# Expert rows kept in one of six buffers, a thirteenth expert slot, and half of each pair's feature transposes on VectorE

## Chip, core and metric

The kernel runs on one core of a Trainium2 chip. The metric is the device time of one execution in microseconds, as the median of several runs.

## What is computed

One decoder layer for 512 prompt tokens and 32 sample tokens of 1024 features: a token mixer (retention and block-sparse attention), a LayerNorm, then a mixture of 32 experts of which every token uses two, and a second LayerNorm. The change lies in the last two steps and in what leads to them:

```python
x = layer_norm(ALPHA * x + y, ln1_g, ln1_b)
x = layer_norm(ALPHA * x + hier_moe(x, ...), ln2_g, ln2_b)
# hier_moe: t is (tokens, 1024); combine holds two nonzero weights per token
hid = silu(einsum('td,edf->tef', t, w_eg)) * einsum('td,edf->tef', t, w_eu)
out = einsum('tef,efd->td', hid * combine[:, :, None], w_ed)
...
```

An expert has a hidden width of 128; its gate and up weights are 1 MB together, its down weights 0.5 MB.

## The kernel before

The kernel is written engine by engine: each engine has its own program, run in the order in which it stands, and engines wait for each other by semaphores. The order around the change is thus written out by hand; no scheduler changes it.

Tokens are in five tiles of rows (`TT`, four of 128 and one of 32 sample rows). After the mixer TensorE makes the output projection tile by tile, VectorE adds the residual and does the first LayerNorm, and the rows (x1) go to HBM as `x1_d`. `turn_x1` transposes a tile for the router, and `router` makes its logits. VectorE then picks two experts for each token and gives every choice a slot: the experts go in 16 pairs, and a pair has 128 slots, 64 for each expert. One-hot matmuls turn this into two index lists, `idx_i` (which token stands in which slot) and `row_i` (where its result is stored). `stay_active` issues matmuls whose results nobody reads.

The expert stage runs over 16 pairs (`PAIRS`), with two buffers (`u`) for what lies between engines:

- POOL gathers the 128 token rows of pair n with an indirect DMA into `xg[n % 4]`, and stores result rows to `rows_d` with another (`send_rows`).
- TensorE turns the rows into features by eight 128 x 128 transposes (`turn_tokens`), makes gate and up for both experts over eight blocks of 128 features (`gate_up`, the loop over k), transposes the hidden rows (`turn_hidden`) and makes the down product (`down`). Its order for pair n: `gate_up(n)`, `turn_tokens(n + 1)`, `down(n - 1)`, `turn_hidden(n)`.
- ScalarE applies SiLU to the gate (`silu`) and copies the transposes out of PSUM (`copy_tokens`, `copy_hidden`).
- VectorE multiplies SiLU and up (`hidden`), and copies the rows of the pair before out of PSUM into `yo` (`expert_rows`), once the store that used that half of `yo` has landed.
- SP loads weights into 12 slots (`SLOTS`): all 12 ahead of the stage, the other 20 as slots come free. Its queue holds the loads in that order, and behind them a load of three tiles of x1.

After the last pair SP loads all result rows back, TensorE sums for each token the rows of its two choices, with weights in diagonal matrices (`dg`, `stack_s`) on top of x1 scaled by `scaled_x1`, and the second LayerNorm ends the kernel, tile by tile in the order 4, 0, 1, 2, 3.

## Time and profile before

| | us |
|---|---|
| three runs | 627.67, 630.2, 631.42 |
| median | 630.2 |
| profiled execution | 626.45 |
| its span | 624.3 |
| TensorE busy | 601.8 (96%) |
| VectorE busy | 299.8 (48%) |
| ScalarE busy | 146.2 (23%) |
| POOL busy | 69.6 (11%) |
| expert stage, first gate and up matmul to last down matmul | about 487 to 593 |

The span goes from the first to the last instruction of the profiled execution; the run's time is 2.15 us longer. The busy share is an average over stages: VectorE, which splits weights in the long projection stage, does little in the expert stage.

### The profile page before, as it was taken

How to read it: one execution, taken by the hardware profiler on the slowest of the kernel's cores; microseconds unless marked ns; L12 is line 12 of the kernel's file. 1: busy time of each engine (PE TensorE's matmuls, PEld its weight loads, DVE VectorE, ACT ScalarE, POOL GpSimd, SP SyncE). 2: the span in 40 equal slices, each digit the busy share in tenths (PEclk: the TensorE clock that was granted, in tenths of full speed). 3: DMA queues.
4: the chain of work that ended last, by engine and by line, in shares of the span. 5: the costliest groups of instructions: out<-in, count | busy, mean ns of one | idle time of the engine just before them, and what ended most of it. 6: DMA issues, size and time to landing. Idle time of an engine off the chain costs nothing. (4 is left out here: it accounts for less than half of the span.)

```text
span 624.3 us, 10486 instructions
## 1 busy us (share of the span) xinstructions
PE 601.8 (96%) x4239; PEld 487.9 (78%) x4239; DVE 299.8 (48%) x589; ACT 146.2 (23%) x300; POOL 69.6 (11%) x74
## 2 busy tenths in 40 slices
PE   8999999999999999999999999999988999999974
PEld 7999777689997676999999999888868655555431
DVE  6434452544328888624355444565468122222237
ACT  4001011210026748500011122131020322222122
POOL 0001400300013000000000000000002233231115
PEclk9999999999999999999999999999988999999998
DMA  9635221235604858122433412199488899999665
GB/s 350 237 101 162 72 73 67 72 139 193 216 9 123 233 145 261 55 83 68 168 108 131 133 37 102 56 400 414 152 319 319 283 406 417 418 413 417 277 247 221
DMA packets 46239, 126.38 MB, mean 202 GB/s; under 512 B 6162, under 2 KB 19602, under 8 KB 41970
## 3 DMA queue, kind: packets, MB, share of 16 engines
q1 hardware_dynamic: 40240, 113.96, 50.0%
q0 software_dynamic: 4608, 8.92, 4.0%
q10 hardware_dynamic: 1346, 2.86, 1.2%
q8 instruction: 32, 0.52, 0.3%
q14 instruction: 13, 0.11, 0.1%
HBM read 115.96 MB, written 17.43 MB: 214 GB/s over the span
## 5 line engine op out<-in xcount | busy, mean ns | idle before, releaser
L750 PE MATMUL ps<-xa_hi,w_hi 128*128 128x272 f32 x496 | 143.8, 290 | 0.0
L752 PE MATMUL ps<-xa_hi,w_lo 128*128 128x272 f32 x496 | 143.1, 289 | 0.0
L751 PE MATMUL ps<-xa_lo,w_hi 128*128 128x272 f32 x496 | 142.8, 288 | 0.0
L1636 DVE CAST w_hi<-w_ring 128x1024 fp32r<-128x1024 f32 x49 | 35.1, 716 | 135.7 <-PE ps L752 65.3
L750 PEld LDWEIGHTS ps<-xa_hi,w_hi 128*128 128x128 f32 x496 | 93.5, 188 | 1.2 <-issue 1.0
L751 PEld LDWEIGHTS ps<-xa_lo,w_hi 128*128 128x128 f32 x496 | 93.4, 188 | 0.0
L752 PEld LDWEIGHTS ps<-xa_hi,w_lo 128*128 128x128 f32 x496 | 93.3, 188 | 0.0
L1638 DVE TENSOR_TENSOR w_lo<-w_ring,w_hi 128x1024 fp32r<-128x1024 f32 x49 | 61.7, 1259 | 1.7
L1180 PE MATMUL ps<-arena,work 128*64 128x256 f32 x416 | 51.2, 382 | 0.0
L1575 POOL DMA_INDIRECT work<-x_rows,idx_i x12 | 12.3, 1026 | 306.1 <-DVE idx_i L2046 279.6
L1180 PEld LDWEIGHTS ps<-arena,work 128*64 128x64 f32 x416 | 30.8, 137 | 13.7 <-ACT work L1463 0.3
L839 PE MATMUL ps<-w_hi,xa_hi 128*128 128x512 f32 x96 | 38.6, 402 | 0.0
L840 PE MATMUL ps<-w_lo,xa_hi 128*128 128x512 f32 x96 | 38.0, 395 | 0.0
L841 PE MATMUL ps<-w_hi,xa_lo 128*128 128x512 f32 x96 | 37.9, 394 | 0.0
L2089 DVE COPY work<-ps 128x512 f32<-128x512 f32 x31 | 20.0, 686 | 35.8 <-PE ps L1195 33.5
L1402 ACT ACTIVATE scratch<-ps,bm 128x544 f32<-128x544 f32 x16 | 11.5, 716 | 109.5 <-PE ps L752 109.5
L1050 PE MATMUL ps<-o_parts,w_hi 128*128 128x272 f32 x128 | 36.9, 288 | 0.0
L1049 PE MATMUL ps<-o_parts,w_hi 128*128 128x272 f32 x128 | 36.9, 288 | 0.0
L1051 PE MATMUL ps<-o_parts,w_lo 128*128 128x272 f32 x128 | 36.9, 288 | 0.0
L2083 DVE TENSOR_TENSOR work<-work,ps 128x128 f32<-128x128 f32 x16 | 4.6, 287 | 49.3 <-ACT work L1468 49.3
L1195 PE MATMUL ps<-arena,work 128*64 128x512 f32 x104 | 27.1, 604 | 0.4 <-ACT work L1472 0.4
L745 PEld LDWEIGHTS ps<-cst,work 128*128 128x128 f32 x112 | 12.4, 140 | 17.1 <-issue 17.1
(313 smaller groups left out, 985.9 us busy)
## 6 DMA issues: line engine op xcount, KB each, us to landing
w_ring<-w_tiles SPq DMA_DIRECT2D x52, 512.0 KB, 3.6
arena<-experts SPq DMA_DIRECT2D x26, 1024.0 KB, 15.0
arena<-experts SPq DMA_DIRECT2D x26, 512.0 KB, 17.8
arena<-kT_pool SPq DMA_DIRECT2D x16, 256.0 KB, 3.3
out<-arena SPq DMA_DIRECT2D x4, 1024.0 KB, 6.3
arena<-v_pool SPq DMA_DIRECT2D x16, 256.0 KB, 3.1
arena<-token_rows SPq DMA_DIRECT2D x8, 512.0 KB, 7.0
arena<-w_out SPq DMA_DIRECT2D x5, 512.0 KB, 4.5
```

Of the source, the lines that this page charges most:

```text
L750: mm(out, w_hi[b][:, w], x_hi[:, k_x, cols], start=start, stop=False)
L751: mm(out, w_hi[b][:, w], x_lo[:, k_x, cols], start=False, stop=False)
L752: return mm(out, w_lo[b][:, w], x_hi[:, k_x, cols], start=False, stop=stop)
L839: mm(out, hi, w[0][:, u, :], start=k == 0, stop=False)
L840: mm(out, hi, w[1][:, u, :], start=False, stop=False)
L841: m = mm(out, lo, w[0][:, u, :], start=False, stop=k == KD - 1)
L1049: mm(out, w_hi[w_buf(m)][:, w], o_r[:, hi + k, cols], start=k == 0, stop=False)
L1050: mm(out, w_hi[w_buf(m)][:, w], o_r[:, lo + k, cols], start=False, stop=False)
L1051: x = mm(out, w_lo[w_buf(m)][:, w], o_r[:, hi + k, cols], start=False, stop=k == 3)
L1180: m = mm(ps[s * CAP:(s + 1) * CAP, 2 + u, 0:2 * P], xgT[:, u, k, s * CAP:(s + 1) * CAP], wgu(slots[s], k), start=k == 0, stop=k == KD - 1)
L1636: v.tensor_copy(w_hi[b][:], w_ring[:, j, :]).then_inc(s_hi, 1)
L1638: v.tensor_tensor(w_lo[b][:], w_ring[:, j, :], w_hi[b][:].bitcast(F32), ALU.subtract).then_inc(done, 1)
```

## The change

Six buffers: POOL gathers into `xg[n % 6]`, and VectorE no longer copies the result rows into `yo` but adds them, in place, to the gathered rows, multiplied by ALPHA for a token's first choice and by 0 for its second (`csl`). The store then leaves from the same buffer, and the next gather into it waits for that store. The weight of each choice is applied to the hidden rows (`wsl`, by a third set of one-hot matmuls), so the sums at the end need neither x1 nor weights.

Thirteenth slot: gate and up weights go into the rest of the x1 tiles, down weights into the place of the LayerNorm parameters; those of the second LayerNorm are loaded later, to `w_ring`, and the x1 reload is gone.

Transposes: from pair 2 on TensorE turns the first four blocks of features and VectorE the last four, in blocks of 32 x 32 (`turn_late_features`); `gate_up` waits for them before its fifth block.

Further: the sample tile's projection comes in three pieces of columns ahead of `router(2)`, its transposes and copies are in two halves, and the numbers of filler matmuls change (21 to 12, 8 to 28).

```diff
-SLOTS = 12
+SLOTS = 13
+ROWS_IN = 6
...
+            return expert(s)[:, 0:2 * D] if s < 12 else arena[:, EW:RING]
...
+            return expert(s)[:, 2 * D:EW] if s < 12 else scratch[:, 0:D]
...
+        xg = [work[:, 7168:8192], w_ring[:, 3, :], work[:, 0:1024], work[:, 1024:2048], work[:, 4352:5376], work[:, 5376:6400]]
...
+        Y_PIECES = ((slice(0, 512), 0), (slice(512, 768), 1), (slice(768, D), 7))
...
             sp.wait_ge(s_x1, TT)
-            sp.dma_start(ln_g, ln2_g.partition_broadcast(P)).then_inc(s_ln2, 16)
-            sp.dma_start(ln_b, ln2_b.partition_broadcast(P)).then_inc(s_ln2, 16)
+            sp.wait_ge(s_x1s, 16 * (TT - 1))
+            sp.wait_ge(s_ln1, 48)
+            sp.wait_ge(s_x1t, TT + 1)
+            load_parts(12, experts_d[12])
...
-            sp.dma_start(x_tm[:, 0:3], x1_d[0:3 * P].rearrange("(t p) n -> p t n", p=P)).then_inc(s_x, 16)
+            sp.dma_start(ln2g, ln2_g.partition_broadcast(P)).then_inc(s_ln2, 16)
+            sp.dma_start(ln2b, ln2_b.partition_broadcast(P)).then_inc(s_ln2, 16)
...
+            for cols, bank in Y_PIECES:
+                out = ps[0:2 * NS, bank, 0:cols.stop - cols.start]
+                for k in range(KD):
+                    hi_lo = m_hi[:, 0, k, 0:2 * NS]
+                    mm(out, hi_lo, wo_part(k, 0)[:, cols], start=k == 0, stop=False)
+                    m = mm(out, hi_lo, wo_part(k, 1)[:, cols], start=False, stop=k == KD - 1)
+                m.then_inc(s_yh, 1)
+            router(TT - 3)
+            turn_x1(TT - 2)
...
-            stay_active(21)
...
+            stay_active(12)
+            pe.wait_ge(s_wt, 1)
+            for n in range(2 * TT):
+                r = P if n % TT < TT - 1 else NS
+                m = mm(ps[:, 5, 0:EVEN], oh_lo[0:r, n].bitcast(F32), eq_w[0:r, n], start=n == 0, stop=n == 2 * TT - 1)
+            m.then_inc(s_ohu, 1)
...
-                for k in range(KD):
-                    m = tr(ps[:, bank + k // 4, (k % 4) * P:(k % 4 + 1) * P], xg[u][:, k * P:(k + 1) * P], P)
+                for k in range(KD if n < 2 else KD // 2):
+                    m = tr(ps[:, bank + k // 4, (k % 4) * P:(k % 4 + 1) * P], xg[n % ROWS_IN][:, k * P:(k + 1) * P], P)
...
+                    if turned and k == KD // 2:
+                        pe.wait_ge(s_xv, turned)
...
-            for t in range(3):
-                scaled_x1(t)
-            for _ in range(8):
+            for _ in range(28):
                 mm(ps[:, 7, 0:P], ident, ident, start=True, stop=True)
...
+                scatter(row_i[:, n:n + 1], xg[n % ROWS_IN], s_ys[n % 2])
...
+            for n in range(PAIRS + ROWS_IN - 1):
                 if n == 2:
-                    pool.wait_ge(s_ohu, 2)
+                    pool.wait_ge(s_ohu, 3)
+                if n == 4:
+                    pool.wait_ge(s_row, 1)
+                    pool.wait_ge(s_nov, 1)
+                if n >= ROWS_IN - 1:
+                    send_rows(n - (ROWS_IN - 1))
+                if n >= PAIRS:
+                    continue
                 if n >= 4:
                     pool.wait_ge(s_xt, n - 3)
...
+                if n >= ROWS_IN:
+                    pool.wait_ge(s_ys[n % 2], 16 * ((n - ROWS_IN) // 2 + 1))
+                gather(xg[n % ROWS_IN], idx_i[:, n:n + 1], s_gx[n % 4])
...
-                v.tensor_tensor(hid[:, u], sg[:, u], ps[:, 2 + u, P:2 * P], ALU.mult).then_inc(s_h, 1)
...
+                v.scalar_tensor_tensor(hid[:, u], sg[:, u], weight, ps[:, 2 + u, P:2 * P], ALU.mult, ALU.mult
+                                       ).then_inc(s_h, 1)
...
-                    m = v.tensor_copy(yo[:, u, q * 512:(q + 1) * 512], ps[:, 4 + 2 * u + q, :])
+                for q in range(2):
+                    cols = slice(q * 512, (q + 1) * 512)
+                    m = v.scalar_tensor_tensor(xg[b][:, cols], xg[b][:, cols], share, ps[:, 4 + 2 * u + q, :],
+                                               ALU.mult, ALU.add)
...
+            def turn_late_features(n):
+                dve.wait_ge(s_gx[n % 4], 16 * (n // 4 + 1))
+                rows = xg[n % ROWS_IN][:, D // 2:D].rearrange("p (k f) -> p k f", k=KD // 2)
+                for i in range(4):
+                    for j in range(4):
+                        a, b = slice(32 * i, 32 * i + 32), slice(32 * j, 32 * j + 32)
+                        m = v.transpose(xgT[b, n % 2, KD // 2:KD, a], rows[a, :, b])
+                m.then_inc(s_xv, 1)
+
+            for n in range(PAIRS + 1):
+                if n < PAIRS:
+                    hidden(n, n % 2, wsl[:, n:n + 1])
+                if 1 <= n < PAIRS - 1:
+                    turn_late_features(n + 1)
+                if n >= 1:
+                    expert_rows(n - 1, (n - 1) % 2, (n - 1) % ROWS_IN, csl[:, n - 1:n])
```

VectorE's queue in the expert stage before, with the semaphores that each instruction waits for; L2083 is the product of SiLU and up, L2089 the copy of a pair's rows:

```order
L2083 TENSOR_TENSOR work<-work,ps 128x128 [waits silu_done]
L2089 COPY work<-ps 128x512 [waits down_done]
L2089 COPY work<-ps 128x512
L2083 TENSOR_TENSOR work<-work,ps 128x128 [waits silu_done]
L2089 COPY work<-ps 128x512 [waits expert_rows_stored0,down_done]
L2089 COPY work<-ps 128x512
```

The same place now; L2093 is the product, L2110 the transposes of the next pair, L2100 the rows of the pair before:

```order
L2093 SCALAR_TENSOR_TENSOR work<-work,lg_s,ps 128x128 [waits silu_done]
L2110 STREAM_TRANSPOSE work<-work 32x4x32 [waits tokens_gathered2]
L2110 STREAM_TRANSPOSE work<-work 32x4x32 x15
L2100 SCALAR_TENSOR_TENSOR work<-work,lg_s,ps 128x512 [waits down_done]
L2100 SCALAR_TENSOR_TENSOR work<-work,lg_s,ps 128x512
L2093 SCALAR_TENSOR_TENSOR work<-work,lg_s,ps 128x128 [waits silu_done]
L2110 STREAM_TRANSPOSE work<-work 32x4x32 [waits tokens_gathered3]
```

The sixteen transposes stand between a pair's product and the rows of the pair before.

TensorE's queue before, from the gate and up matmuls of pair 2 on; L1180 is `gate_up`, L745 a transpose, L1195 `down`:

```order
L1180 MATMUL ps<-arena,work 64x256 [waits expert_gate_up_loaded5,expert_gate_up_loaded4,tokens_copied]
L1180 MATMUL ps<-arena,work 64x256 x15
L745 MATMUL ps<-cst,work 128x128 [waits tokens_copied,tokens_gathered3]
L745 MATMUL ps<-cst,work 128x128 x7
L1195 MATMUL ps<-arena,work 64x512 [waits expert_down_loaded3,expert_rows_evacuated,expert_down_loaded2,hidden_copied]
L1195 MATMUL ps<-arena,work 64x512 x3
L745 MATMUL ps<-cst,work 128x128 [waits hidden_ready]
```

The same place now, with L1197 for `gate_up`, L756 for a transpose and L1212 for `down`:

```order
L1197 MATMUL ps<-arena,work 64x256 [waits expert_gate_up_loaded5,expert_gate_up_loaded4,tokens_copied]
L1197 MATMUL ps<-arena,work 64x256 x7
L1197 MATMUL ps<-arena,work 64x256 [waits tokens_turned_by_vector]
L1197 MATMUL ps<-arena,work 64x256 x7
L756 MATMUL ps<-cst,work 128x128 [waits tokens_copied,tokens_gathered3]
L756 MATMUL ps<-cst,work 128x128 x3
```

The sixteen gate and up matmuls are in two halves with a wait for VectorE between, and four transposes follow where eight did.

POOL's queue in the middle of the stage before; L1575 is a gather, L1579 a store:

```order
L1575 DMA work<-x_rows,idx_i 128x1024 [waits tokens_transposed,slot_rows_ready]
L1579 DMA token_rows<-work,row_i 1145x1024 [waits expert_rows_evacuated]
L1575 DMA work<-x_rows,idx_i 128x1024 [waits tokens_transposed]
L1579 DMA token_rows<-work,row_i 1145x1024 [waits expert_rows_evacuated]
L1575 DMA work<-x_rows,idx_i 128x1024 [waits tokens_transposed]
```

The same place now (L1583 and L1587):

```order
L1587 DMA token_rows<-work,row_i 1145x1024 [waits expert_rows_evacuated]
L1583 DMA work<-x_rows,idx_i 128x1024 [waits tokens_transposed]
L1587 DMA token_rows<-w_ring,row_i 1145x1024 [waits expert_rows_evacuated]
L1583 DMA work<-x_rows,idx_i 128x1024 [waits expert_rows_stored0,tokens_transposed]
L1587 DMA token_rows<-work,row_i 1145x1024 [waits expert_rows_evacuated]
```

A gather now waits for a store as well.

## Rows read from the trace of the kernel before

**Rows 1.** Chain that ended last, one pair: start us, us, what.

```profile
571.48 3.60 PE ps L1180 x32
575.08 1.02 PE ps L745 x8
...
578.23 3.60 PE ps L1180 x32
```

**Rows 2.** TensorE's timeline, last pair: start, us, instruction, count, [idle before, releaser].

```profile
584.92 3.67 PE L1180 MATMUL ps<-arena,work 128*64 128x256 f32 x32
...
590.93 1.94 PE L1195 MATMUL ps<-arena,work 128*64 128x512 f32 x8 [0.37 <-ACT work L1472]
```

**Rows 3.** Last down weights, issue to landing; a stretch: PE, PEld, DVE, ACT, POOL, clock, DMA, GB/s.

```profile
L691 SPq DMA_DIRECT2D arena<-experts x1: 2804/2804/2804, 567.4 to 567.4; - x1
...
DMA to landing us min/median/max: 21.6/21.6/21.6
...
560.00:563.00 3.00, 3.00 (x26) 1.81 (x24) 0.29 (x1) 0.64 (x2) 0.86 (x1) 1.00 1.03 414
```

**Rows 4.** Timeline of TensorE, ScalarE and VectorE, one pair.

```profile
519.16 0.38 PE L1180 MATMUL ps<-w_ring,work 128*64 128x256 f32 x1
...
521.10 0.28 ACT L1468 ACTIVATE work<-ps 128x128 f32<-128x128 f32 x1 [3.34 <-PE ps L1180]
...
521.41 0.29 DVE L2083 TENSOR_TENSOR work<-work,ps 128x128 f32<-128x128 f32 x1 [2.78 <-ACT work L1468]
```

**Rows 5.** VectorE's groups by line and form: busy us, mean ns, idle before.

```profile
L2089 DVE COPY work<-ps 128x512 f32<-128x512 f32 x31 | 20.0, 686 | 35.8 <-PE ps L1195 33.5 <-DMA token_rows<-work,row_i 2.4
L2138 DVE SCALAR_TENSOR_TENSOR arena<-ps,lmv,scratch 128x512 f32<-128x512 f32 x8 | 5.6, 747 | 0.1
L1658 DVE COPY arena<-ps 32x128 f32 x8 | 2.2, 269 | 0.0
L2072 DVE TENSOR_SCALAR lg_s<-cst 128x128 f32<-128x128 f32 x1 | 0.2, 227 | 0.0
```

**Rows 6.** VectorE's timeline, instructions with no wait between them.

```profile
231.45 0.88 DVE L1752 BATCH_NORM_STATS2 gstat<-ps 128x6 f32<-128x128 f32 x4
...
478.50 0.18 DVE L2046 SCALAR_TENSOR_TENSOR idx_i<-ps,cst 128x25 int32<-128x25 f32 x1 [0.82 <-PE ps L1157]
478.60 0.17 DVE L2048 TENSOR_SCALAR work<-ps 128x25 f32<-128x25 f32 x1
...
483.16 0.15 DVE L2070 COPY lg_s<-ps 128x10 f32<-128x10 f32 x1
483.32 0.15 DVE L2071 COPY lg_s<-ps 32x1 f32<-32x1 f32 x1
```

**Rows 7.** VectorE's timeline, the product of pair 1.

```profile
494.71 0.29 DVE L2083 TENSOR_TENSOR work<-work,ps 128x128 f32<-128x128 f32 x1 [2.25 <-ACT work L1468]
```

**Rows 8.** DMA issues of POOL: kind, count, median us to landing.

```profile
token_rows<-work,row_i POOLq DMA_INDIRECT x16, 8.1
...
work<-x_rows,idx_i POOLq DMA_INDIRECT x12, 8.2
```

**Rows 9.** TensorE's timeline around the sample tile.

```profile
450.25 1.87 PE L1094 MATMUL ps<-wr,w_ring 128*128 128x36 f32 x16
...
460.52 0.43 PE L745 MATMUL ps<-cst,arena 32*128 32x32 f32 x4 [0.67 <-DVE arena L1930]
```

**Rows 10.** Timelines of VectorE and TensorE after the experts.

```profile
594.10 0.69 DVE L2089 COPY work<-ps 128x512 f32<-128x512 f32 x1 [2.36 <-DMA token_rows<-work,row_i]
...
600.26 1.95 PE L1244 MATMUL ps<-cst 128*128 128x128 f32 x16
602.14 1.90 PE L1253 MATMUL ps<-arena,lg_s 96*32 96x512 f32 x4
```

**Rows 11.** Stretches ahead of the routing: columns as in rows 3.

```profile
458.00:461.00 3.00, 2.28 (x20) 2.05 (x20) 2.89 (x5) 0.29 (x1) 0.00 (x0) 1.00 0.96 395
461.00:464.00 3.00, 2.28 (x23) 2.09 (x24) 0.92 (x6) 2.10 (x4) 0.00 (x0) 0.62 1.04 425
```

More of the change, by code:

```diff
@@ L525, in wd @@
         def wd(s, half):
-            return expert(s)[:, 2 * D + half * 512:2 * D + (half + 1) * 512]
+            return down_of(s)[:, half * 512:(half + 1) * 512]
         @block.sync
@@ L661, in load_parts @@
             def load_parts(s, rows):
-                sp.dma_start(expert(s)[:, 0:GU], rows[:, 0:GU]).then_inc(s_e[s], 16)
-                sp.dma_start(expert(s)[:, GU:EW], rows[:, GU:EW]).then_inc(s_ed[s], 16)
+                sp.dma_start(gate_up_of(s), rows[:, 0:GU]).then_inc(s_e[s], 16)
+                sp.dma_start(down_of(s), rows[:, GU:EW]).then_inc(s_ed[s], 16)
             for s in range(3):
@@ L1077, in _, with turn_x1 @@
             first_rows(2).then_inc(s_y, 1)
-            def turn_x1(t):
+            def turn_x1(t, k0=0, k1=KD):
                 r = P if t < 4 else NS
-                pe.wait_ge(*((s_x1, t + 1) if t < 4 else (s_xh, 1)))
+                if t < 4:
+                    pe.wait_ge(s_x1, t + 1)
+                elif k0 == 0:
+                    pe.wait_ge(s_xh, 1)
+                else:
+                    pe.wait_ge(s_x1, TT)
                 pe.wait_ge(s_x1c, t)
-                for k in range(KD):
-                    if t == 4 and k == 4:
-                        pe.wait_ge(s_x1, t + 1)
+                for k in range(k0, k1):
                     m = tr(ps[:, 4 + k // 4, (k % 4) * P:(k % 4) * P + r], x_tm[0:r, t, k * P:(k + 1) * P], r)
@@ L1093, in router @@
                 for k in range(KD):
+                    if t == TT - 1 and k == 4:
+                        pe.wait_ge(s_x1c, TT + 1)
                     m = mm(ps[0:r, 6, t * 36:(t + 1) * 36], x1T[:, k, 0:r], wr[:, k, :],
@@ L1096, in router @@
                 m.then_inc(s_lg, 1)
-            for t in range(1, TT):
-                r = P if t < 4 else NS
+            for t in range(1, TT - 1):
                 if t >= 2:
@@ L1102, in _ @@
                 for half in range(2):
-                    out, cols = ps[0:r if t < 4 else 2 * NS, 2 * (t % 2) + half, :], slice(half * 512, (half + 1) * 512)
+                    out, cols = ps[:, 2 * (t % 2) + half, :], slice(half * 512, (half + 1) * 512)
                     for k in range(KD):
@@ L1461, in copy_tokens @@
                     act.wait_ge(s_gu, n)
-                for q in range(2):
+                for q in range(banks):
                     m = A(xgT[:, u, 4 * q:4 * q + 4, :], ps[:, bank + q, :].rearrange("p (c n) -> p c n", c=4), ACT.Identity)
@@ L1602, in _ @@
             with pool.If(nov > 0):
+                for u in range(2):
+                    pool.wait_ge(s_ys[u], 16 * PAIRS // 2)
                 with pool.Fori(0, nov) as i:
@@ L2057, in _ @@
             v.tensor_copy(row_i[:], row_f[:]).then_inc(s_row, 1)
+            tt_(eq_w, eq_hi[:].bitcast(F32), wts[:].rearrange("p c t -> p (c t)").unsqueeze(2)
+                .to_broadcast([P, 2 * TT, EVEN]), ALU.mult).then_inc(s_wt, 1)
+            ts_(csl, second, -ALPHA, ALPHA, ALU.mult, ALU.add)
+            for c in range(2):
+                r = slice(c * NS, (c + 1) * NS)
+                m = v.tensor_copy(stack_s[r], ident[r, r])
+            m.then_inc(s_dg, 1)
             i1 = incl[0:1]
@@ L2085, in expert_rows @@
-            def expert_rows(n, u, free, halves=2):
+                v.scalar_tensor_tensor(hid[:, u], sg[:, u], weight, ps[:, 2 + u, P:2 * P], ALU.mult, ALU.mult
+                                       ).then_inc(s_h, 1)
+            def expert_rows(n, u, b, share):
                 dve.wait_ge(s_dn, n + 1)
-                free()
-                for q in range(halves):
-                    m = v.tensor_copy(yo[:, u, q * 512:(q + 1) * 512], ps[:, 4 + 2 * u + q, :])
+                for q in range(2):
+                    cols = slice(q * 512, (q + 1) * 512)
+                    m = v.scalar_tensor_tensor(xg[b][:, cols], xg[b][:, cols], share, ps[:, 4 + 2 * u + q, :],
+                                               ALU.mult, ALU.add)
@@ L2090, in expert_rows @@
                 m.then_inc(s_ye, 1)
-            def four_pairs(i):
-                for q in range(4):
-                    n, u = 4 * i + q, q % 2
-                    hidden(n, u)
-                    if isinstance(n, int) and n == 0:
-                        continue
-                    def stored():
-                        if not (isinstance(n, int) and n < 3):
-                            dve.wait_ge(s_ys[1 - u], 16 * (2 * i + (q - 1) // 2))
-                    expert_rows(n - 1, 1 - u, stored)
```

174 lines of the change are left out of this document (66 added, 108 removed).

## The prediction

> **What bounds the kernel now.** I read the chain of waits first, then the timeline of each engine in the expert stage, the landing times of the expert weights, and the DVE groups by shape. The chain runs through TensorE alone in the expert stage: gate and up matmuls, eight transposes, down matmuls, one transpose of the hidden rows, back to back [rows 1]. One pair of experts takes 578.23 - 571.48 = 6.75 us, of which the gate and up matmuls are 3.60 and the eight transposes 1.03. TensorE waits for nothing there, so whatever leaves its queue is gained, until something else is late.
>
> That something is close: the weights. The last down weights are issued at 567.4 and land 21.6 us later, at 589.0; TensorE uses them at 590.93 [rows 2, 3]. DMA moves 414 GB/s at a share of 1.03 there [rows 3]. So the stage has two bounds 1.9 us apart, and VectorE and ScalarE are idle for most of it.
>
> **The change part by part.**
>
> Pairs 2 to 15 (14 of 16) lose four of the eight transposes on TensorE: 1.03 / 2 = 0.51 us each, 7.1 us in all, and the cycle of TensorE alone is 6.75 - 0.51 = 6.24 us. What the four did now stands on VectorE as 16 transposes of 32 x 4 x 32 elements per pair, and their place is the point. In VectorE's queue the turning of pair n+1 stands behind the product of pair n (the order rows), which needs the SiLU of pair n, which needs all gate and up matmuls of pair n. The second half of the gate and up matmuls of pair n+1 waits for that turning. So there is a new ring: second half of gate and up, SiLU, product, 16 transposes, second half of the next pair.
>
> Its parts: from the start of the second half (fifth of eight feature blocks, 519.16) to the start of the product (521.41) 2.25 us [rows 4]. The product takes 0.29 [rows 4]; it gains a scalar per partition, and the group with such a scalar takes 747 ns where a plain 512-column copy takes 686 [rows 5], so +0.06. Waking TensorE I take at 0.06: VectorE starts 0.03 after the SiLU's end (521.10 + 0.28) [rows 4], and TensorE loads weights first. Together 2.66 us, plus sixteen times c, the spacing of two transposes.
>
> The trace has no VectorE transpose, so c is bounded by the nearest rows. Below: four independent 128-column instructions of equal partitions take 0.88 together, (0.88 - 0.28) / 3 = 0.20 apart, each overlapping the next [rows 6]. Above: one that does not overlap costs its whole time, 0.27 for the 32 x 128 copy [rows 5], plus a gap. Which of the two holds is in four rows: two small instructions on all partitions start 0.10 apart though each lasts 0.18 (478.50, 478.60), but where the second works on partitions 32 to 63 it starts 0.16 after the first, which lasted 0.15 (483.16, 483.32) [rows 6]. So a change of the group of 32 partitions makes the next wait for the end of the one before. In the inner loop each transpose writes to another group than the last, and all sixteen are of that kind. I take c = 0.27 + 0.01 (the gap) + 0.02 for filling the block, 0.30 us; from 0.28 (no filling) to 0.335 (a block of 32 columns filled first at the rate of the rows, 0.27 against 0.15 for 128 and 10 columns, thus some 0.03 to 0.04 more).
>
> The Trainium skill, "VectorE: DVE Perf Modes", section "Two Vector instructions with no wait between them", has the rule: an instruction whose input or output starts in another quadrant of 32 partitions than the last one's is held until all earlier ones have finished. It speaks against this change; by it every one of the sixteen is held, without it c would be 0.20 and the first rival below would be the forecast. The same page, section "The three transpose paths", gives 311 ns for a 128 x 128 block transpose in bf16; with that for c the sum would come out 11 x 0.224 = 2.5 us above mine; no row of this trace shows it.
>
> With c = 0.30 the ring is 2.66 + 4.80 = 7.46 us, against 6.75 now. It starts with the product of pair 1 at 494.71 [rows 7], which is not moved: turning of pair 2 ends 494.71 + 0.35 + 4.80 = 499.86, that of pair 15 after 13 rings (96.98) at 596.84, and its gate and up matmuls end 1.96 later, 598.80. Now they end at 584.92 + 3.60 = 588.52 [rows 1, 2]. **+10.3 us.** Each 0.01 us of c weighs 14 x 16 x 0.01 = 2.24 us.
>
> In that case all else in the stage is covered. VectorE has 0.35 + 4.80 + 2 x 0.75 = 6.65 us of work in 7.46. Expert rows now leave by scalar_tensor_tensor (0.75 [rows 5]) instead of a copy, behind the turning and beside the matmuls. The thirteenth slot takes one expert (1.57 MB, 3.8 us at 414 GB/s) out of the stream, so the last land by 585 and are needed more than 10 us later: worth nothing here, and 3.8 us if TensorE is the faster. The six buffers make POOL's gather of pair n wait for the store of pair n-6 and stand behind the store of pair n-5; TensorE and VectorE wait for that gather. Gather and store land in 8.2 and 8.1 us [rows 8]; with 2 us for their issue, two rings, and SiLU, product, turning and rows (7.0) a buffer is taken for 18.3 + 14.9 + 7.0 = 40.2 us, within six rings of 44.8.
>
> **Before the experts.** The sample tile's matmuls no longer have a router (450.25, 1.87 us, some 1.7 of them on the queue) between their halves and are cut in three, so VectorE's chain on them ends earlier; the router of tile 2 moves behind them. The transposes of the sample tile, at 460.52 after 0.67 us of idling [rows 9], can start 0.67 earlier at once, and their second half, the copies and the router follow without the wait for VectorE between. Gain between 0.7 and 1.9; I take **-1.7**, nearer the removed router. The ten weighted one-hot matmuls take the place of nine filler matmuls ahead of the first gather's landing and cost nothing unless that lands earlier; the third gather now waits for them, but its rows are wanted only behind two gate and up groups.
>
> **After the experts.** The last rows need no free buffer any more: today VectorE starts its last half at 594.10 [rows 10], 3.3 us after the down matmuls began, and ends at 594.79, 6.27 after the last gate and up. Then: 4.28 for the down matmuls plus 0.06 and 1.43 for two halves on one engine, 5.77: -0.5. The reload of x1 and its scaled matmuls go; 28 fillers at 1.95 / 8 = 0.244 us take 6.83 where the sample rows' matmul came 602.14 - 594.79 = 7.35 later [rows 10]: 0 to -0.5, I take -0.4, because the loads of rows stay ahead of it. VectorE's five final tiles stay one unbroken row of work. **-0.9.**
>
> Sum: +10.3 - 1.7 - 0.9 = +7.7 us. The profiled execution took 626.45 us (span 624.3, 2.15 around it), so 634.2; the median of the three runs, 630.2, is 3.75 above it, and 7.7 on that is **637.9 us**.
>
> **Rivals.**
>
> *The transposes overlap* (c = 0.20 to 0.22). The ring is 5.9 to 6.2 and TensorE's 6.24 decides: its 7.1 us are gained, until weights are late. Those land at 589.0 - 3.8 - 1.7 = 583.5, while TensorE would want them at 590.93 - 1.7 - 7.1 = 582.1; so -7.4 up to the last down matmuls and -0.9 after, 8.3 us less, **621.9**. For it: same-partition rows overlap [rows 6], and the whole change (fewer weights in the stream, no x1 reload) fits such a stage. Against it: the rows at 483.16. It decides from c below 0.252; at 0.266 before and after are equal. The six buffers would be taken for 18.3 + 12.5 + 5.4 = 36.2 of 37.4 us, just short of binding.
>
> *Held but short* (c = 0.25 to 0.28). The 128 x 128 SBUF instruction at 227 ns [rows 5] plus 0.02 would give 0.245 and 630.2 - 4.6 = 625.6; at 0.27 it is 631.2. For it: those rows are nearest if a transpose runs like a copy from SBUF. Against: only a 32-partition copy at 0.27 is of this shape.
>
> *The clock falls in the gap.* TensorE would idle 1.2 us per pair. After 458 to 461 us, where it was busy 2.28 of 3.00 us, the granted clock was 0.62, a mix of the 2.4 and 1.2 GHz levels [rows 11]. If the second halves all ran at the lower level, 14 x 1.9 us would come on top: some 664. Against it: in the ring TensorE works 6.2 of 7.5 us.
>
> **How the numbers follow.** Forecast (c from 0.28 to 0.335) 0.58; overlapping 0.21; held but short 0.16; clock 0.05. A measurement of this kernel can tell about 0.5%, 3.15 us, from no change. That is c from 0.252 to 0.28: 0.13. Faster: overlapping and the short end of the second, 0.25; slower 0.62. The likeliest case alone spans 633 to 646 (c = 0.28 to 0.335: 7.7 - 4.5 and 7.7 + 7.8). The range must take in the overlapping case as well: 621.5 to 646.
>
> **What would show it.** Right: VectorE's transposes 0.28 to 0.33 us apart without overlap, TensorE waiting about 1.2 us in the middle of each gate and up group for VectorE, a cycle of 7.2 to 8 us, weights landing long before use. Wrong: transposes 0.20 apart, TensorE back to back at 6.24, or waiting for weights near the end; or the wait of the gathers for stores showing up as TensorE's.

## The result and the profile after

| | before | after |
|---|---|---|
| runs, us | 627.67, 629.29, 630.2, 631.42 | 640.19, 642.52, 642.87, 644.78 |
| median, us | 629.75 | 642.69 |
| profiled execution, us (its span) | 626.45 (624.3) | 642.52 (640.7) |
| ratio of the times | | 1.0221, 95% interval 1.0195 to 1.0246 |

The change made the kernel slower by 2.0 to 2.5%; the two medians are 12.9 us apart, and their quotient is 1.0205 (the ratio in the table is not worked out from the medians). The forecast was 637.9 us in a range of 621.5 to 646.0: the sign and the range held, the likeliest value was 4.8 us short. The profiled execution of before lies 3.3 us under the median of its runs, so the two spans stand 16.4 us apart; stretches below are taken from these two, and what the medians say is told from the runs.

The page of the kernel after, its busy times and the chain of work that ended last:

```profile
PE 600.0 (94%) x4215; PEld 486.7 (76%) x4215; DVE 369.8 (58%) x816; ACT 138.9 (22%) x285; POOL 69.5 (11%) x74
...
PE 78%; DVE 16%; DMA 2%; issue 1%; ACT 1%; SPq 0%; DVEq 0%; POOLq 0%; ACTq 0%
DVE work L2110 10%; PE ps L761 10%; PE ps L763 10%; PE ps L762 10%; PE ps L1197 5%; PE ps L850 4%; PE ps L756 4%; PE ps L851 3%; PE ps L852 3%; PE ps L1061 3%; PE ps L1060 3%; PE ps L1062 3%; PE ps L1121 2%; PE ps L1123 2%; PE ps L1122 2%;
```

VectorE's transposes (line 2110) now stand in the chain with 10% of the span. One pair in the timeline of the kernel after (it answers to [rows 1, 2] and [rows 4]; start us, us, instruction, count, idle before it and its releaser):

```profile
534.19 0.35 DVE L2093 SCALAR_TENSOR_TENSOR work<-work,lg_s,ps 128x128 f32<-128x128 f32 x1 [0.92 <-ACT work L1479]
...
534.46 5.04 DVE L2110 STREAM_TRANSPOSE work<-w_ring 32x128 f32<-32x128 f32 x16
...
539.55 1.95 PE L1197 MATMUL ps<-arena,work 128*64 128x256 f32 x16 [1.12 <-DVE work L2110]
...
541.55 0.28 ACT L1479 ACTIVATE work<-ps 128x128 f32<-128x128 f32 x1 [4.68 <-PE ps L1197]
...
541.86 0.35 DVE L2093 SCALAR_TENSOR_TENSOR work<-work,lg_s,ps 128x128 f32<-128x128 f32 x1 [0.92 <-ACT work L1479]
```

This is the ring that was forecast. The first half of gate and up ends, TensorE idles 1.12 us for line 2110 and begins the second half at 539.55; SiLU follows at 541.55, the product at 541.86, and the product of the pair before was at 534.19: a cycle of 7.67 us, where TensorE alone took 6.75. Later cycles are 7.73. The wait stands in every pair. TensorE's waits in the stage (line, releaser: us, times, longest):

```profile
PE ps L1197 <- DVE work L2110: 16.4, 14, 1.4
```

16.4 us in 14 pairs, and nothing else but one wait of 0.4. How close the transposes stand, in the chain of the kernel after in order of time (start us, us):

```profile
528.98 0.01 issue
528.99 0.30 DVE work L2110
529.31 0.30 DVE work L2110
```

Each starts 0.01 to 0.02 after the end of the one before: 302 ns on the mean, 0.316 us apart, 5.04 for sixteen. None overlaps another; only the first of the sixteen, which stays in the group of the product ahead of it, starts before that has ended (534.46, where the product takes until 534.54). The page's stretches of the same time say what is not the cause (columns as in [rows 3]):

```profile
520.00:540.00 20.00, 16.63 (x117) 7.94 (x115) 17.47 (x53) 2.58 (x7) 5.06 (x5) 1.00 1.02 416
```

The clock stays at 1.00 (2.4 GHz) although TensorE idles once in each pair. The weights are early: of the last down weights the trace has, from issue to landing,

```profile
L701 SPq DMA_DIRECT2D arena<-experts x1: 328/328/328, 567.0 to 567.0; - x1
...
DMA to landing us min/median/max: 16.5/16.5/16.5
```

567.0 + 16.5 = 583.5 ([rows 3]: 589.0), and the down matmuls of the last pair begin at 605.34.

Outside the stage the two spans differ as well. The start, in the timeline of the kernel after:

```profile
474.77 0.73 PE L1167 MATMUL ps<-pair_of_slot,slot_in_pair 128*128 128x26 f32 x5 [2.07 <-DVE pair_of_slot L2053]
...
477.35 4.57 PE L1149 MATMUL ps<-cst 128*128 128x128 f32 x24
...
477.96 1.24 POOL L1583 DMA_INDIRECT work<-x_rows,idx_i  x1 [278.11 <-DVE idx_i L2058]
...
481.76 2.63 PE L1177 MATMUL ps<-work,slot_in_pair 128*128 128x26 f32 x20
...
484.32 1.97 PE L756 MATMUL ps<-cst,work 128*128 128x128 f32 x8
...
486.08 1.83 PE L756 MATMUL ps<-cst,w_ring 128*128 128x128 f32 x8
...
493.29 0.35 DVE L2093 SCALAR_TENSOR_TENSOR work<-work,lg_s,ps 128x128 f32<-128x128 f32 x1 [8.68 <-ACT work L1479]
...
495.75 0.35 DVE L2093 SCALAR_TENSOR_TENSOR work<-work,lg_s,ps 128x128 f32<-128x128 f32 x1 [2.10 <-ACT work L1479]
```

and in that of the kernel before, rows that were not shown yet:

```profile
469.63 0.28 PE L1138 MATMUL ps<-selected,earlier 128*128 128x32 f32 x1 [1.43 <-DVE selected L1997]
...
479.66 1.24 POOL L1575 DMA_INDIRECT work<-x_rows,idx_i  x1 [279.65 <-DVE idx_i L2046]
...
484.57 1.06 PE L745 MATMUL ps<-cst,work 128*128 128x128 f32 x8 [0.56 <-DMA work<-x_rows,idx_i]
...
492.18 0.29 DVE L2083 TENSOR_TENSOR work<-work,ps 128x128 f32<-128x128 f32 x1 [7.17 <-ACT work L1468]
```

In the kernel after, the matmul that ranks the tokens (469.63 before) starts at 467.86, 1.8 us earlier, as forecast. Then it is lost: the product of pair 0 stands 22.55 us behind it before the change and 25.43 after, that of pair 1 is at 495.75 instead of 494.71 [rows 7]. The twelve fillers take 4.57 us, and the weighted one-hot matmuls (line 1177) begin behind them and hold TensorE until 484.3. The first gather, issued at 477.96, landed 4.0 us later by its trace, at 482.0 (4.7 us before the change, 479.66 to 484.3), so its rows lay there for 2.3 us. The transposes of the first two gathers then take 1.97 and 1.83 instead of 1.06. The clock tells why (columns as in [rows 3]):

```profile
478.00:479.00 1.00, 1.00 (x7) 1.00 (x6) 0.83 (x6) 0.00 (x0) 1.00 (x1) 0.50 0.53 213
...
482.00:483.00 1.00, 1.00 (x10) 0.93 (x9) 0.33 (x3) 0.00 (x0) 0.00 (x0) 1.00 0.50 176
...
486.00:487.00 1.00, 1.00 (x7) 1.00 (x6) 0.00 (x0) 0.67 (x2) 0.69 (x2) 0.50 0.25 41
```

TensorE's granted clock is 0.50 (1.2 GHz) at 478 and again at 486, with 1.00 between. Before the change it fell too, but from 472 to 475.4, over fillers alone, and the index matmuls behind them began at 476.49, when their input was ready:

```profile
472.00:473.00 1.00, 1.00 (x7) 1.00 (x7) 0.86 (x5) 0.00 (x0) 0.00 (x0) 0.50 1.04 430
```

An estimate from these rows: at 1.00 the 24 filler instructions would take 2.8 us (42 of them took 4.96 before the change) instead of the 4.4 up to 481.76, and from the first transposes to the gate and up of pair 0 it would be 2.24 us as before (484.57 to 486.81) instead of 3.52 (484.32 to 487.84). The two together are the 2.9 us lost (25.43 - 22.55). So the lower clock over the same queue is enough to account for the loss; no run had both stretches at 1.00, so this is argued and not shown.

The end, in the timeline of the kernel after (it answers to [rows 10]):

```profile
615.79 1.90 PE L1260 MATMUL ps<-arena,lg_s 64*32 64x512 f32 x4 [0.49 <-DMA arena<-token_rows]
...
620.35 7.07 PE L1263 MATMUL ps<-arena,cst 128*64 128x512 f32 x24 [2.65 <-DMA arena<-token_rows]
...
623.65 1.29 DVE L2140 BATCH_NORM_STATS2 lst<-ps 128x6 f32<-128x512 f32 x2 [2.83 <-PE ps L1263]
```

The last result rows are done 5.74 us after the last gate and up (603.00 to 608.74; forecast 5.77) and the sample rows' matmul follows 7.05 after that (forecast 6.95). But the first tile of prompt rows comes 11.6 after, where it came 10.1 after before the change: its rows land later, TensorE idles 2.65 us, the clock is at 0.50 from 621 to 624, and VectorE's statistics of that tile begin 14.9 instead of 12.3 us after the last rows. All that follows is moved with them.

| stretch | forecast | between the two traces |
|---|---|---|
| up to the product of pair 1 | -1.7 | 495.75 - 494.71 = +1.0 |
| from there to the end of gate and up of pair 15 | +10.3 | 107.25 - 93.81 = +13.4 |
| from there to the end | -0.9 | 37.7 - 35.8 = +1.9 |

### The profile page after: what moved, and what is told of

Same layout as the page of the kernel before. It is cut to its first block, busy times and chain, and to the rows that moved or that the text cites. A ratio compares the mean times of both kernels' runs of the same rounds, so it can differ in the third digit from the quotient of the medians.

```text
span 640.7 us, 10626 instructions
## 1 busy us (share of the span) xinstructions
PE 600.0 (94%) x4215; PEld 486.7 (76%) x4215; DVE 369.8 (58%) x816; ACT 138.9 (22%) x285; POOL 69.5 (11%) x74
## 4 chain that ended last, share of the span: by engine, by line
PE 78%; DVE 16%; DMA 2%; issue 1%; ACT 1%; SPq 0%; DVEq 0%; POOLq 0%; ACTq 0%
DVE work L2110 10%; PE ps L761 10%; PE ps L763 10%; PE ps L762 10%; PE ps L1197 5%; PE ps L850 4%; PE ps L756 4%; PE ps L851 3%; PE ps L852 3%; PE ps L1061 3%; PE ps L1060 3%; PE ps L1062 3%; PE ps L1121 2%; PE ps L1123 2%; PE ps L1122 2%; PE ps L897 2%
## 5 line engine op out<-in xcount | busy, mean ns | idle before, releaser
L1197 PE MATMUL ps<-arena,work 128*64 128x256 f32 x416 | 53.8, 385 | 12.9 <-DVE work L2110 12.9
L2110 DVE STREAM_TRANSPOSE work<-work 32x128 f32<-32x128 f32 x192 | 58.0, 302 | 2.5
L1197 PEld LDWEIGHTS ps<-arena,work 128*64 128x64 f32 x416 | 29.8, 136 | 31.2 <-DVE work L2110 17.9
L1583 POOL DMA_INDIRECT work<-x_rows,idx_i x13 | 13.4, 1028 | 289.2 <-DVE idx_i L2058 278.1
L1212 PE MATMUL ps<-arena,work 128*64 128x512 f32 x96 | 27.0, 604 | 0.4 <-ACT work L1483 0.4
L850 PEld LDWEIGHTS ps<-w_hi,xa_hi 128*128 128x128 f32 x96 | 18.0, 188 | 8.3 <-issue 4.2
L1060 PEld LDWEIGHTS ps<-o_parts,w_hi 128*128 128x128 f32 x128 | 24.1, 188 | 0.0
```

Of the source, the lines that this page charges most:

```text
L850: mm(out, hi, w[0][:, u, :], start=k == 0, stop=False)
L1060: mm(out, w_hi[w_buf(m)][:, w], o_r[:, hi + k, cols], start=k == 0, stop=False)
L1197: m = mm(ps[s * CAP:(s + 1) * CAP, 2 + u, 0:2 * P], xgT[:, u, k, s * CAP:(s + 1) * CAP], wgu(slots[s], k), start=k == 0, stop=k == KD - 1)
L2110: m = v.transpose(xgT[b, n % 2, KD // 2:KD, a], rows[a, :, b])
```

## The experiments

Theory A was the prediction's: a ring through VectorE, made of held transposes and of their place behind the product. Against it stood that the buffers, the weighted rows or the load order hold the stage up, and that a transpose merely takes 0.30. For the start and the end, which the prediction had missed, there were two ideas: the queue ahead of the first rows, and the clock. Each run stands against runs of the kernel before in the same session (medians 628.38 to 628.87); the ratios, with 95% intervals, are to those, and again not quotients of medians. The kernel after, by its ratio of 1.0221, would be at 642.3 there.

**Undoing the turning alone.**

```diff
-                for k in range(KD if n < 2 else KD // 2):
+                for k in range(KD):
...
-                gate_up(pair_slots(n), u, lambda s: (s_e[pair_slots(n)[s]], 16 * ((2 * n + s) // SLOTS + 1)), max(n - 1, 0))
+                gate_up(pair_slots(n), u, lambda s: (s_e[pair_slots(n)[s]], 16 * ((2 * n + s) // SLOTS + 1)))
...
-                        copy_tokens(n + 1, 1 - q % 2, banks=1)
+                        copy_tokens(n + 1, 1 - q % 2)
...
-                if 1 <= n < PAIRS - 1:
-                    turn_late_features(n + 1)
```

> The changed kernel with one part undone: TensorE turns all eight feature blocks of every pair again, ScalarE copies both halves, VectorE turns nothing; six buffers, the thirteenth slot, the weighted product and rows, the new start and end stay. Theory A (the ring through VectorE is the loss): the cycle goes back from 7.69 to TensorE's 6.75 us, gate and up of pair 15 end 93.8 us after the product of pair 1 as before the change instead of 107.3, so 13.4 us less than 642.7: 629.3 (627.5 to 631). Rival B (the buffers, the weighted rows or the later slots hold the stage up): the cycle stays above 7.2 us and the time above 636.

630.31 us, ratio 1.0036 (1.0014 to 1.0057). TensorE is back to back; its timeline (same columns):

```profile
581.26 3.67 PE L1197 MATMUL ps<-arena,work 128*64 128x256 f32 x32
...
588.02 3.67 PE L1197 MATMUL ps<-arena,work 128*64 128x256 f32 x32
```

588.02 - 581.26 = 6.76, and gate and up of pair 15 end 93.9 us after the product of pair 1. So the turning alone costs about 12 us, and the rest of the change (six buffers, the thirteenth slot, weighted rows, start and end) 0.9 to 3.6, where 2.6 of gain had been forecast for it.

**Transposes that stay in their group.**

```diff
-                        m = v.transpose(xgT[b, n % 2, KD // 2:KD, a], rows[a, :, b])
+                        m = v.transpose(work[:, 8192:8704].rearrange("p (k t) -> p k t", k=4)[a, :, b], rows[a, :, b])
```

> The changed kernel with the sixteen transposes writing to a spare tile in the group of 32 partitions that they read from, so that 12 of 16 neighbours stay in one group and 4 change it; TensorE waits for them as before. Left out: the second half of the token features of pairs 2 to 15 is not turned, TensorE uses what lay there. Theory A (a change of the group holds each transpose until the one before it has ended): the 12 come 0.20 to 0.22 us apart, the 4 at 0.316, together 3.7 to 3.9 instead of 5.04 us; the cycle falls by 1.15 to 1.35 us, to 6.35 to 6.5, and the time by 15 to 17.5 us to 625 to 628. Rival B (a transpose of this size simply takes 0.30 and never overlaps): spacing 0.316 throughout, cycle 7.69, 642.7.

625.90 us, ratio 0.9961 (0.9933 to 0.9990). VectorE's timeline in this kernel:

```profile
537.31 0.35 DVE L2093 SCALAR_TENSOR_TENSOR work<-work,lg_s,ps 128x128 f32<-128x128 f32 x1 [1.04 <-ACT work L1479]
537.58 3.57 DVE L2110 STREAM_TRANSPOSE work<-work 32x128 f32<-32x128 f32 x16
...
543.63 0.35 DVE L2093 SCALAR_TENSOR_TENSOR work<-work,lg_s,ps 128x128 f32<-128x128 f32 x1 [1.04 <-ACT work L1479]
```

and its group of transposes (busy us, mean ns, idle before):

```profile
L2110 DVE STREAM_TRANSPOSE work<-work 32x128 f32<-32x128 f32 x174 | 38.4, 270 | 0.5
```

(3.57 - 0.27) / 15 = 0.22 us apart on the mean of the fifteen steps, twelve of which keep the group, though each lasts 0.27: they overlap, and the cycle is 543.63 - 537.31 = 6.32. The same sixteen that change the group at each step stand (5.04 - 0.30) / 15 = 0.316 apart and last 0.302. The hold is thus shown, and so is the bound that the prediction put behind it. TensorE's waits in this kernel:

```profile
PE ps L1197 <- DMA arena<-experts: 1.7, 1, 1.7
...
PE ps L1212 <- DMA arena<-experts: 1.1, 1, 1.1
```

At 6.32 us a pair the weights are late, by 2.8 us in all.

**Turning ahead of the product.**

```diff
-                if n < PAIRS:
-                    hidden(n, n % 2, wsl[:, n:n + 1])
                 if 1 <= n < PAIRS - 1:
                     turn_late_features(n + 1)
+                if n < PAIRS:
+                    hidden(n, n % 2, wsl[:, n:n + 1])
```

> The changed kernel with one order changed: VectorE turns pair n+1 ahead of the product of pair n, not behind it. Theory A (the ring, that is the order, and not the amount of work on VectorE, makes the 7.69): the transposes no longer wait for the gate and up matmuls of pair n; VectorE's own 5.04 + 0.35 + 1.41 us plus small gaps are then the bound, 6.85 to 7.0, and the time falls by 9 to 11 us to 632 to 634. Rival B (the product, now behind the transposes, comes too late for the hidden rows' transpose and opens another ring): the cycle is 7.3 or more and the time 638 or above.

628.72 us, ratio 1.0003 (0.9983 to 1.0023), where 632 to 634 had been expected. VectorE's timeline in this kernel:

```profile
528.17 5.04 DVE L2110 STREAM_TRANSPOSE work<-w_ring 32x128 f32<-32x128 f32 x16
533.25 0.35 DVE L2093 SCALAR_TENSOR_TENSOR work<-work,lg_s,ps 128x128 f32<-128x128 f32 x1
533.51 1.40 DVE L2100 SCALAR_TENSOR_TENSOR work<-work,lg_s,ps 128x512 f32<-128x512 f32 x2
534.83 5.04 DVE L2110 STREAM_TRANSPOSE work<-work 32x128 f32<-32x128 f32 x16
```

No transposes are gone and none is shorter, yet 13.6 us are: the place in the queue made the ring. VectorE is now the bound, at 534.83 - 528.17 = 6.66 us; 6.85 to 7.0 had been expected, but neighbours that keep their group overlap by some 0.09.

**Three and two blocks on VectorE.** Both kernels alter the split and the place of TensorE's wait (here with two blocks); VectorE's sixteen transposes then have 96 or 64 columns.

```diff
-                for k in range(KD if n < 2 else KD // 2):
+                for k in range(KD if n < 2 else KD - 2):
...
-                    if turned and k == KD // 2:
+                    if turned and k == KD - 2:
...
+                if banks == 1:
+                    A(xgT[:, u, 4:KD - 2, :], ps[:, 1, 0:(4 - 2) * P].rearrange("p (c n) -> p c n", c=4 - 2), ACT.Identity)
```

> The changed kernel with VectorE turning three feature blocks of each pair instead of four (sixteen transposes of 96 columns instead of 128), TensorE five, and TensorE's wait ahead of the sixth block; ScalarE copies the fifth block in a small extra instruction. Theory A: a transpose costs a fixed part and a part per column, about 0.27 for 96 columns; with two instead of... three quarters of the second half behind the wait the ring is 7.69 - 0.49 - 16 x 0.045 = 6.5 us, near TensorE's 6.75 - 0.38 = 6.37; time 642.7 - 13 x 1.2 = 627 (625.5 to 629). Rival B (a transpose costs the same whatever its columns): ring 7.2, time 636.3.

> The changed kernel with VectorE turning two feature blocks of each pair (sixteen transposes of 64 columns), TensorE six with its wait ahead of the seventh block. A transpose lasted 302 ns with 128 columns and 269 with 96, so 236 with 64, 0.25 apart: 4.0 us for sixteen; the ring is 0.98 + 0.41 + 0.26 + 4.0 + 0.06 = 5.7 us, under TensorE's 6.75 - 0.26 = 6.49. Theory A: TensorE is back to back, cycle 6.49, 642.7 - 13.3 x 1.2 = 626.7, and 1 us under it at most where the rows at the end land early. Rival B (expert weights are now late, as they were where the cycle was 6.32): TensorE waits for weights at pairs 14 and 15 and the time is 628 or above.

Three blocks: 627.54 us, the same as before within 0.5% (1.0003, 0.9983 to 1.0023). Two: 626.63, ratio 0.9955 (0.9928 to 0.9982). VectorE's timeline with three:

```profile
529.57 0.35 DVE L2095 SCALAR_TENSOR_TENSOR work<-work,lg_s,ps 128x128 f32<-128x128 f32 x1 [0.49 <-ACT work L1481]
529.83 4.51 DVE L2112 STREAM_TRANSPOSE work<-w_ring 32x96 f32<-32x96 f32 x16
...
536.26 0.35 DVE L2095 SCALAR_TENSOR_TENSOR work<-work,lg_s,ps 128x128 f32<-128x128 f32 x1 [0.49 <-ACT work L1481]
```

and with two:

```profile
562.62 0.35 DVE L2095 SCALAR_TENSOR_TENSOR work<-work,lg_s,ps 128x128 f32<-128x128 f32 x1 [0.86 <-ACT work L1481]
562.89 3.98 DVE L2112 STREAM_TRANSPOSE work<-work 32x64 f32<-32x64 f32 x16
...
569.22 0.35 DVE L2095 SCALAR_TENSOR_TENSOR work<-work,lg_s,ps 128x128 f32<-128x128 f32 x1 [0.92 <-ACT work L1481]
```

Sixteen take 5.04, 4.51 and 3.98 us with 128, 96 and 64 columns (302, 269 and 236 ns each): 33 ns for every 32 columns, and by these three 0.17 us that do not go with the columns. With three blocks the ring is 6.69 and still decides; with two TensorE does, at 6.54 (gate and up of pairs 14 and 15 begin at 578.21 and 584.75), and waits neither for VectorE nor for weights, only once, 0.7 us, for a gather.

**The start.** Three kernels change numbers of fillers only; the first of them, on the kernel after:

```diff
-            stay_active(17)
+            stay_active(31)
...
-            stay_active(12)
+            stay_active(16)
             pe.wait_ge(s_wt, 1)
...
+            stay_active(4)
```

> The changed kernel with filler matmuls moved ahead of the experts, nothing else: 31 instead of 17 while TensorE waits for the slots, 16 instead of 12 ahead of the weighted one-hot matmuls, 4 behind them. Theory A (the start was lost because TensorE idled 2.07 us ahead of 474.77, its granted clock then fell to 0.50 from 477.4 to 480.6 and from 484.4 to 487.5, and the weighted one-hots ended 1.5 us after the first rows had landed): the transposes of the first rows start at 482.9 instead of 484.32 and take 1.06 instead of 1.97 and 1.83 us, the product of pair 1 comes at 493.0 to 493.5 instead of 495.75; 642.7 - 2.4 = 640.3. Rival B (the clock falls because of the narrow one-hot matmuls themselves, whatever stands around them): the clock falls again behind them, the transposes take 1.8 to 2.0, and the time stays within 1 us of 642.7.

642.15 us, ratio 1.0221 (1.0184 to 1.0259): no change against the kernel after, as rival B said. The clock no longer falls ahead of the one-hot matmuls, but it still falls behind them (columns as in [rows 3]):

```profile
484.00:485.00 1.00, 1.00 (x10) 0.96 (x9) 0.09 (x1) 0.00 (x0) 0.00 (x0) 1.00 0.37 135
486.00:487.00 1.00, 1.00 (x6) 1.00 (x6) 0.00 (x0) 0.00 (x0) 0.89 (x1) 0.50 0.00 0
```

TensorE had been busy without a break since 470, at 1.00; what it did last before the fall were the twenty matmuls of 26 columns. The sixteen fillers also took 3.84 us where 2.1 were free, so that the one-hots began some 1.5 us later than they could; the run does not price the queue. On two blocks the same fillers:

> Two feature blocks on VectorE and the moved filler matmuls together. Theory A: both gains add, the stage is TensorE's 6.49 us a pair and starts 2.4 us earlier; about 624 (622.5 to 625.5). Rival B: the weights, which come in a stream that does not start earlier by as much, bound the end; TensorE waits for them in the last three pairs and the time is that of two blocks alone.

625.61 us, ratio 0.9954 (0.9932 to 0.9976), the same as two blocks alone; the gains do not add, but not for the reason of rival B: no wait for weights stands in the trace, the start is simply no earlier. With five fillers instead of twelve, and two behind:

> Two feature blocks on VectorE, and five filler matmuls instead of twelve ahead of the weighted one-hot matmuls, two behind them. In the changed kernel the transposes of the first rows start 16.4 us after the rank matmuls, where the kernel before starts them at 14.9, when the rows have landed; the weighted one-hots are ready for at 11.6 after and stand behind fillers until 13.9. Theory A (the queue of fillers and one-hots is what keeps TensorE past the landing): the transposes start at 14.9 to 15.1, 1.4 us earlier, and the time is 626.6 - 1.4 = 625.2. Rival B (the granted clock decides it, and falls all the more with fewer fillers): the transposes start no earlier than 16 us after, or run at half speed and lose it again; 626 or above.

627.79 us, ratio 0.9983 (0.9967 to 0.9999): worse than twelve, if anything. TensorE's timeline in this kernel:

```profile
470.22 0.28 PE L1156 MATMUL ps<-selected,earlier 128*128 128x32 f32 x1 [0.29 <-DVE selected L2011]
...
483.04 4.79 PE L1177 MATMUL ps<-work,slot_in_pair 128*128 128x26 f32 x20
...
488.77 1.91 PE L756 MATMUL ps<-cst,work 128*128 128x128 f32 x8
```

The one-hots now take 4.79 instead of 2.63 us, and the first transposes start 18.6 instead of 16.5 us after the ranks. Rival B's outcome holds: the clock falls ahead of the fillers here as well, but with five of them it stays at 0.50 until 492.0, over the one-hots too, where with twelve it was back at 482.9, and what the shorter queue gave is lost. In all four traces with five fillers it came back at 489.0 or later. From the rank matmul to the product of pair 0 the kernel before takes 22.55 us, and the thirteen traces with the one-hots in TensorE's queue between 24.1 (two blocks, with the transposes at 1.10 and 1.04 us) and 27.4 (this one). Even those 1.6 of the shortest are not the queue's alone: over most of that kernel's fillers the clock was at 0.50 (479.5 to 482.9), and they took 4.3 us. Clock and queue were not separated by a run; the estimate with the result puts the loss down to the clock.

**Three blocks, turned first.** Both edits above on three blocks, with the fillers of the first start kernel.

> Three feature blocks on VectorE, turned ahead of the product of the pair before, and the moved filler matmuls. VectorE has 4.51 + 0.35 + 1.41 less about 0.2 of overlap = 6.1 us of work a pair, TensorE 6.75 - 0.39 = 6.36. Theory A: TensorE back to back at 6.37, two us less over the stage than with two blocks: 622.3. Rival B (weights bound the stage from about 6.4 us downwards): TensorE waits 1 to 3 us for expert weights in pairs 13 to 15, and the time is within 1 us of that with two blocks.

626.02 us, ratio 0.9961 (0.9941 to 0.9981): no better than two blocks, as rival B said, but not for its reason, as TensorE waits only 0.3 us for weights instead of 1 to 3. Its cycle is 6.44 where 6.37 had been expected, and TensorE waits 0.9 us once for a product; what eats the rest is not settled.

**The end.** Four fillers between the sample rows and the first tile, on top of the fewer ones at the start.

```diff
+                if t == 0:
+                    for _ in range(4):
+                        mm(ps[:, 2, 0:P], ident, ident, start=True, stop=True)
                 pe.wait_ge(s_yg[t], 32)
```

> The same, and four filler matmuls between the sample rows' matmuls and those of the first tile of prompt rows. Theory A (TensorE's idle time there, 0.8 to 2.7 us, lets the granted clock fall to 0.50 in some executions, which costs 1.3 us each time): the group for the first tile takes 1.94 us, and the median falls by 0.5 to 1 us to 624.5. Rival B (the late landing of the rows, not the clock, holds it): no change within 0.5 us.

626.83 us, ratio 0.9969 (0.9953 to 0.9985), 1.0 us under the kernel without them (0.9967 to 0.9999): the intervals overlap, so this stays open. In the three traces with the four fillers the first tile's matmuls take 1.94 us:

```profile
605.06 1.94 PE L1266 MATMUL ps<-arena,cst 128*64 128x512 f32 x8 [0.52 <-DMA arena<-token_rows]
```

In the ten without them they ran at the lower clock in five.

**The thirteenth slot.**

```diff
-SLOTS = 13
+SLOTS = 12
...
-            load_parts(12, experts_d[12])
```

> The same with twelve expert slots instead of thirteen. Theory A (with TensorE at 6.49 us a pair the weights of the last pairs are the next bound, and the thirteenth slot took 1.57 MB, 3.8 us at 414 GB/s, out of the stream): the last weights land 3 to 4 us later and TensorE waits 1 to 3 us for them; 626 to 628. Rival B (the weights land early enough either way): within 0.5 us of the same with thirteen.

629.71 us, ratio 1.0017 (0.9998 to 1.0036), 2.9 above the same with thirteen, where 626 to 628 had been expected. TensorE's timeline has the reason:

```profile
587.81 3.67 PE L1196 MATMUL ps<-arena,work 128*64 128x256 f32 x32 [2.44 <-DMA arena<-experts]
```

So the slot is worth 2.9 us at 6.54 us a pair. That it is worth nothing in the kernel after follows from the landing times only; that was not run.

**The rest without the turning.**

> TensorE turns all eight blocks, with the fewer fillers and the four of the tail. Theory A (what the rest of the change lost at the start and the end is the queue ahead of the first rows and the clock in the tail): 630.3 - 1.4 - 0.6 = 628.3, the same as the kernel before within 0.2%. Rival B (weighted rows or buffers cost something in the stage): 630 or above, with a cycle over 6.75.

629.58 us, ratio 1.0012 (0.9995 to 1.0029): within 0.2% of the kernel before, as theory A said, but 1.3 us above its 628.3. The cycle is 6.76, so weighted rows and buffers cost nothing in the stage; the start is as slow as with the fewer fillers above, so the change of fillers did not win it back.

The best version is that with two blocks: 626.63 us, 0.45% faster than the kernel before (0.2 to 0.7) and about 2.5% faster than the change as made. The two kernels with the moved fillers, on two blocks and on three turned first, cannot be told from it.

## Why the prediction came out as it did

**What bounds the kernel.** Right: TensorE back to back at 6.75, the weights close behind. The run that got down to 6.32 was stopped by the weights, as [rows 3] had let expect.

**Held or overlapping.** Right, and from four rows [rows 6]. The Trainium skill, "VectorE: DVE Perf Modes", section "Two Vector instructions with no wait between them", has the rule that an instruction which starts in another quadrant of 32 partitions waits until all earlier ones have finished. The traces agree: 0.22 apart with the group kept in twelve of fifteen steps, 0.316 with it changed each time. Only "all sixteen" was one too many: the first starts in the product's group and was not held.

**The size of c.** The step "0.27 + 0.01 (the gap) + 0.02 for filling the block, 0.30" was short: a transpose lasts 302 ns and the gap is 0.014, so 0.316, within the 0.28 to 0.335 given. By [rows 5] a copy of this shape takes 0.269, 0.033 less; that is the 0.03 to 0.04 which the upper end took for filling the block, though it added them to 0.30, which has 0.02 of it already. That filling is what takes the 0.033 was not shown. The Trainium skill, "VectorE: DVE Perf Modes", section "The three transpose paths", gives 311 ns for a 128 x 128 block transpose in bf16; the trace's 302 for 32 x 128 in fp32 is near it. With the Trainium skill's 311 as c the estimate would have been 2.5 us higher, 640.4.

**The ring.** 7.46 was forecast, 7.67 to 7.73 measured: sixteen transposes 5.04 instead of 4.80, second half to product 2.31 to 2.36 instead of 2.25, product to first transpose 0.26 instead of 0.35. Thirteen rings at 0.23 too little are 3.0 us, nearly all of the stage's +13.4 against +10.3. The mechanism was right, the term mis-sized.

**The thirteenth slot and six buffers.** Nothing in this stage, as said: weights land at 583.5 (forecast by 585), and no wait of TensorE or VectorE in the stage leads to a gather. With TensorE the faster the slot was priced at 3.8 us and gave 2.9.

**Before the experts.** This step failed. Its first half came true in this trace, in part by luck: the ranks come 1.8 us earlier, but over the thirteen traces with the same code ahead of the ranks it is 0.6 later to 1.8 earlier, 0.6 earlier on the mean, short of the 0.7 to 1.9. The sentence that failed is that the ten weighted one-hot matmuls "cost nothing unless that lands earlier". They are twenty instructions that take 2.63 us at the higher clock and 4.79 at the lower, and they ended 2.4 us after the first rows had landed. The rows did land earlier, by 0.6 us against the ranks; but more weighs that the sentence holds at the higher clock only: there, by the estimate with the result, the queue would have been done no later after the ranks than the transposes began before the change. The lower clock lay over the fillers here, and over the first transposes in eleven of the thirteen traces. Instead of -1.7 the first ring began 1.0 later.

**After the experts.** The two parts that were worked out came as said (5.74 for 5.77, 7.05 for 6.95). What failed is what was not worked out: that "VectorE's five final tiles stay one unbroken row of work". In this execution the prompt rows landed 1.5 us later against the last rows and met the lower clock, and VectorE idled 2.83 us ahead of their first tile: +1.9 instead of -0.9. It is not the same in every execution: in the ten traces with this end the stretch from the last rows to the end was 29.0 to 32.2 us, 32.0 in that of the kernel after; the one before the change has 29.5. Why the rows land late in some of them was not tested.

**The rivals.** Overlap and a short c are refuted by the rows above. The rival of a clock that falls in the gap is refuted for the gap, where it stayed at 1.00; it fell at the start and the end, where the prediction had not looked for it.

By the runs the ring cost about 12 us (10.3 forecast) and all else 0.9 to 3.6 (-2.6 forecast). All three parts missed to the same side, and that the range held is in part luck: the 16.4 us between the two traces, put on 630.2 as the prediction put its 7.7, would be 646.6, outside it.

## What to carry to other kernels

Before work is moved to an idle engine, draw the ring it closes: half of the transposes cost 12 us behind the product; the same sixteen ahead of it cost nothing, and half as many columns gained 0.45%. Choose the share by the ring and the engine's whole load, not by halves. Small matmuls that take the place of fillers are not free: they are as much part of the queue, and a queue that just fits at the higher clock ends too late at the lower (here the twenty took 2.63 or 4.79 us). Size such a queue at both.

## What was not expected of the hardware

- A transpose of 32 partitions lasts 236, 269 and 302 ns with 64, 96 and 128 columns, so halving the columns takes only a fifth off.
- The transposes of 128 columns lasted 302 ns on the mean where each changed the group, and 270 where twelve of the fifteen steps kept it.
- With the first start kernel the granted clock was at 0.50 from 485.6 to 489.0, after TensorE had been busy at 1.00 for 15 us, and right behind twenty matmuls of 26 columns; idle time right ahead is thus not needed for it. In two of the thirteen traces it was at 1.00 over the first transposes (1.10 and 1.04 us with two blocks).
